# A whole encoder layer on eight cores: the ckv projection moved into the kv norm loop, the dv projection moved ahead of the rotary tables, and the memory cross-attention calls overlapped

## Chip, cores and metric

One Trainium2 chip, all 8 NeuronCores, one launch. Each core computes half of the sequence (1025 query rows) of one of the four batch entries, and nothing is exchanged between cores. The metric is device time in microseconds (us) of the slowest core.

## What is computed

One layer of a bidirectional encoder, in float32 at the edges and bfloat16 inside. Cut to what the change touches:

```python
h = rms_norm(x)                                   # x: (4, 2048, 2048)
z = h @ w_in                                      # split into c_q, c_kv, k_pe, dq, dk, dv, gate_logits
kv = rms_norm(c_kv) @ w_ukv                       # c_kv: 512 wide
k_pe, dk = rope(k_pe), rope(dk)                   # dv has no rope
x = x + (g_a * mla_attention(...) + g_b * diff_attention(dq, dk, dv)) @ w_out
x = x + memory_cross_attention(rms_norm(x), rms_norm(mem))   # mem: 256 tokens, 4 heads of 128
x = x + conv_ffn(rms_norm(x))
out = rms_norm(x)
```

with, for the cross-attention,

```python
sc = einsum('bqhd,bkhd->bhqk', q, k) * 128 ** -0.5
o = einsum('bhqk,bkhd->bqhd', softmax(sc), v)
```

## The kernel before, in words

Activations are kept transposed: features on the 128 partitions, tokens in the free dimension. Key-side tensors have 2048 tokens in four groups of 512 (`KG`), query-side tensors 1025 tokens in three groups of 342, 342 and 341 (`QG`). A projection of 2048 features is 16 matmuls into one PSUM bank per group of tokens, followed by one copy out of the bank on ScalarE (ACT).

**How order and waits come about.** All work is written by hand as a list (`Prog.add`), each engine runs its own entries in that order, and `Prog.emit` turns read and write keys into semaphore waits. The helpers `act` (L341), `tt` (L344), `ts` (L348, L351), `stt` (L355), `vcopy` (L359), `recip` (L362), `mm` (L365) and `dma` (L369) record the operations, so the rows of the profile show a helper's line; the tile names tell the step. SBUF is an arena (`Arena`) with first-fit placement: a buffer that is placed over released ones waits, at its first use, for the last users of every buffer it overlaps (`P.pending`). Where a buffer lands thus decides what it waits for. Weights come through `wload`: a casting DMA of 1 MB (in bfloat16) issued on GpSimd's queue (POOL) into a ring of 3 slots (4 from the mixer output stage on). Activations come by DMAs on SyncE's queue (SP).

**The key side, in program order.**
1. For each of four blocks of 512 tokens: load `xblk` (4 MB, two buffers), then `norm_T`: 16 squares on ACT (`n_sq`), 16 matmuls with a matrix of ones (the sum over features), square root on ACT (`n_rstd`), reciprocal on VectorE (DVE), 16 multiplications on DVE (`hkv<-xblk`). The scratch buffers of a call lie where those of the call before lay.
2. `xblk` is released; the weight slots `wsl`, `ckv32` and `ropet` are placed in its room, so the first weight load waits for the last multiplication.
3. The ckv projection: 4 columns of 128 by 4 groups, 16 matmuls each, copied to `ckv32` on ACT.
4. `rope_tables`: sine and cosine of 2048 positions, a chain of DVE operations on 128x2048, one ACT sine, a second DVE chain, one ACT cosine; then the scalar lambda (`lamc`).
5. `norm_T` over `ckv32` into `ckvn` ("n2").
6. The k_pe projection with rope (4 groups), the dk projection with rope (32 groups), the dv projection (32 double groups of 256 columns). A rope step is: copy by ACT, one matmul with a permutation matrix, three DVE operations.

After that come the query-side tables and norm (`hq`), dq, differential attention (DVE copies and reciprocals per call, matmuls of 341 or 342 columns), the cq projection, MLA attention, the mixer output (`w_o_mla`, `w_o_diff`, gates), `w_out` added to `xres`.

**The cross-attention.** `norm_T` of `xres` into `h2` ("n5"), load of `mem32` (2 MB) and its norm into `memn` ("n6"), projections `qx`, `kx`, `vx`; then 4 heads by 3 groups, 12 calls of `attn_core`. With 256 keys a call has a single pair of key chunks: 2 score matmuls, one exponential on ACT, 4 matmuls (2 with `vx` into bank 6, 2 with ones into bank 7), then on DVE a copy of each bank, a reciprocal and a multiplication into `oc`. `attn_core` looks 2 pairs ahead inside one call, and never across calls. The projection of `oc` and the gated convolution FFN follow.

Of the kernel before, what the change touches and what calls it, by code (L numbers as in the profile page):

```python
# [285 lines left out]
def _build_body(nc, P, stop_after):  # L286
# [208 lines left out]
    bankc = {"i": 0}  # L495

    def nbank(lst):
        b = lst[bankc["i"] % len(lst)]
        bankc["i"] += 1
        return b  # L500

    for blk2 in range(2):
        wk, wv = wload(w_in[:, C_CKV + blk2 * 256:C_CKV + (blk2 + 1) * 256], KC, 256)
        for cl in range(2):
            cc = blk2 * 2 + cl
            for g, (c0, n) in enumerate(KG):
                bank = nbank([2, 3, 4, 5])
# [20 lines left out]


    norm_T(lambda kc, c0, n: ckv32[:, kc, c0:c0 + n], lambda kc, gi: ("ckv32", kc, gi),  # L530
           lambda kc, c0, n: ckvn[:, kc, c0:c0 + n], lambda kc, gi: ("ckvn", kc, gi),
           4, KG[:int(os.environ.get("NG", "4"))], CS_GKV, 512, "n2", [0, 1])
    checkpoint(21, [("ckvn", ckvn)])
    A.release("ckv32")
# [28 lines left out]
    checkpoint(23, [("ckvn", ckvn), ("kpe", kpe), ("dk", dk)])  # L563
    for cb in range(4):
        wk, wv = wload(w_in[:, C_DV + cb * 256:C_DV + (cb + 1) * 256], KC, 256)
        for tp in range(8):
            bank = nbank([2, 3, 4, 5])
            for sub in range(2):
                tc = tp * 2 + sub
                for kc in range(KC):  # L570
                    mm(ps[:, bank, sub * 256:(sub + 1) * 256], hkv[:, kc, tc * 128:(tc + 1) * 128], wv[:, kc, :],
                       kc == 0, kc == KC - 1, [wk, ("hkv", tc // 4, kc)], bank)
            act(dv[:, tp * 2:tp * 2 + 2, cb * 256:(cb + 1) * 256],
                ps[:, bank, :].rearrange("p (a b) -> p a b", a=2), AF.Copy, [PSK(bank)], [("dv", tp, cb)])
# [328 lines left out]
    for h in range(4):  # L903
        for g, (c0, n) in enumerate(QG):
            def after(O, ok, rs, rsk, h=h, g=g, c0=c0, n=n):
                tt(oc[:, h, c0:c0 + n], O, rs, ALU.mult, [ok, rsk], [("oc", h, g)])

            attn_core(
                abufs, 2, n,
                [(lambda kc, h=h: kx[:, h, kc * 128:(kc + 1) * 128],  # L910
                  (qx[:, h, c0:c0 + n], [("qx", h, g)]),
                  lambda kc, h=h: [("kx", h)])],
# [142 lines left out]
```

How the kernel before makes its waits and increments, by code:

```python
            def run(engh, e):  # L167
                waited = {}
                for op in prog.by_eng[e]:
                    for d in sorted(op.deps):
                        p = prog.ops[d]
                        if p.is_dma:
                            key, val, sem = ("d", p.dma_sem), p.dma_val, dsem[p.dma_sem]
                        else:
                            key, val, sem = ("e", p.eng), p.cnt, esem[p.eng]
                        if waited.get(key, 0) >= val:
                            continue
                        engh.wait_ge(sem, val)
                        waited[key] = val
                        if _DBG_EMIT:
                            print("  [%s] op%d wait %s >= %d" % (e, op.id, key, val))
                    if _DBG_EMIT:
                        print("[%s] op%d %s sig=%s cnt=%d dma=%s" % (e, op.id, "none" if op.fn is None else "", op.sig, op.cnt, op.dma_sem if op.is_dma else ""))
                    if op.fn is None:
                        continue
                    ins = op.fn(engh)
                    if op.is_dma:
                        ins.then_inc(dsem[op.dma_sem], 16)
                    elif op.sig:
                        ins.then_inc(esem[e], 1)
```

## Time and profile before

| | us |
|---|---|
| median of 2 runs | 3269.01 (3267.99 to 3270.02) |
| the profiled execution | 3279.52 |
| its span on the slowest core (core 4) | 3278.0 |
| spans of the 8 cores | 3244.4 to 3278.0 |

Busy on core 4: TensorE (PE) 83% of the span, DVE 42%, ACT 29%, GpSimd 8%. Times in rows of the trace are microseconds from the start of the span of core 4; a matmul group's busy time ends at a modelled end. The granted clock is TensorE's: 1.00 is 2.4 GHz, 0.50 is 1.2 GHz. DMA sizes are of what is written.

### The profile page before, as it was taken

Reading aid. Unit: us, or ns where it says so; the run is one execution under the profiler, and the core shown is the slowest. Engines: PE = TensorE matmul, PEld = TensorE weight load, DVE = VectorE, ACT = ScalarE, POOL = GpSimd, SP = SyncE. Lnnn points to the kernel's source line nnn. Section 1 sums busy time; section 2 is a strip of 40 time slices with the busy share of each in tenths; the row PEclk is TensorE's granted clock in tenths of the full one; section 3 lists DMA queues with packets and bytes.
Section 4 is the critical chain, followed back from the end, with each engine's and each line's share of the span. In section 5 each row is a group of like instructions: output and inputs, shape, how many; then the busy total and the mean of one; then the engine's idle time right before and its main releaser. Section 6 shows DMA issues by size and latency. Waiting matters only on the chain.

```text
span 3278.0 us, 45996 instructions; the slowest of 8 cores (3244.4 to 3278.0 us)
## 1 busy us (share of the span) xinstructions
PE 2715.2 (83%) x17543; PEld 1688.3 (52%) x17568; DVE 1363.3 (42%) x1813; ACT 953.6 (29%) x1639; POOL 264.3 (8%) x212
## 2 busy tenths in 40 slices
PE   3568891777777768999799998868999999999994
PEld 0223580444444434565466665444666666666662
DVE  4454204444444443333222221567543544544534
ACT  4131112145665634555211110313211211201212
POOL 0000000000000000000000010001211211211210
PEclk7789995988998988999899999878999999999996
DMA  7422234100000031010366678425766866867753
GB/s 221 44 26 26 27 40 107 29 1 1 1 1 1 1 41 15 9 12 4 41 76 78 78 115 143 70 37 55 74 78 69 78 75 68 78 78 69 75 71 103
DMA packets 375332, 181.40 MB, mean 55 GB/s; under 512 B 190032, under 2 KB 362448, under 8 KB 374992
## 3 DMA queue, kind: packets, MB, share of 16 engines
q0 software_dynamic: 353664, 131.94, 36.6%
q1 hardware_dynamic: 21456, 46.52, 4.8%
q8 instruction: 147, 2.41, 0.3%
q14 instruction: 65, 0.53, 0.1%
HBM read 301.97 MB, written 8.40 MB: 95 GB/s over the span
## 4 chain that ended last, share of the span: by engine, by line
PE 75%; DVE 12%; DMA 5%; ACT 3%; issue 3%; DVEq 0%; another core or an unknown queue 0%; ACTq 0%; POOL 0%; SPq 0%; POOLq 0%
PE ps L365 75%; DVE ssb L362 3%; DVE n_rstd L362 2%; DMA wsl<-w_in 2%; DMA wsl<-w_out 1%; ACT ropet L341 1%; DMA xblk<-xkvT 1%; DVE hkv L355 1%; DMA xqb<-xqT 1%; DVE h L355 1%; DVE hq L355 1%; DVE xres L355 1%; DVE ssb L359 1%; ACT n_sq L341 1%; ACT pT L341 1%
## 5 line engine op out<-in xcount | busy, mean ns | idle before, releaser
L365 PE MATMUL ps<-h,wsl 128*128 128x342 bf16 (+1 forms) x4416 | 652.4, 309 | 4.5 <-DVE h L355 3.8
L365 PEld LDWEIGHTS ps<-h,wsl 128*128 128x128 bf16 x4416 | 429.4, 97 | 226.6 <-issue 11.6
L341 ACT ACTIVATE pT<-ps 128x684 bf16<-128x684 f32 (+1 forms) x588 | 420.1, 741 | 264.5 <-PE ps L365 242.4
L365 PE MATMUL ps<-pT,ones 128*128 128x342 bf16 (+1 forms) x1176 | 366.0, 320 | 0.0
L365 PE MATMUL ps<-hq,wsl 128*128 128x342 bf16 (+1 forms) x2112 | 332.0, 311 | 35.4 <-DMA wsl<-w_in 35.4
L365 PE MATMUL ps<-aT,wsl 128*128 128x342 bf16 (+1 forms) x2112 | 316.9, 313 | 17.4 <-DVE aT L344 17.4
L341 ACT ACTIVATE ubuf<-ps 128x342 f32<-128x342 f32 (+1 forms) x264 | 120.3, 456 | 714.5 <-PE ps L365 714.5
L344 DVE TENSOR_TENSOR xres<-ps,xres 128x342 f32<-128x342 f32 (+1 forms) x288 | 147.3, 514 | 321.7 <-PE ps L365 304.7
L365 PEld LDWEIGHTS ps<-hq,wsl 128*128 128x128 bf16 x2112 | 206.4, 98 | 140.5 <-issue 36.3
L365 PEld LDWEIGHTS ps<-aT,wsl 128*128 128x128 bf16 x2112 | 207.8, 98 | 125.9 <-issue 18.7
L365 PE MATMUL ps<-n_sq,ones 128*128 128x342 bf16 (+3 forms) x299 | 110.4, 414 | 187.6 <-ACT n_sq L341 160.8
L365 PE MATMUL ps<-pT,dv 128*128 128x342 bf16 (+1 forms) x768 | 241.4, 324 | 17.3 <-ACT pT L341 16.7
L355 DVE SCALAR_TENSOR_TENSOR cbuf<-ubuf,cst,cbuf 128x1025 f32<-128x1025 f32 x176 | 226.5, 1287 | 18.7 <-DVE cbuf L355 0.5
L365 PE MATMUL ps<-dqm,dk 128*128 128x342 bf16 (+1 forms) x768 | 173.6, 331 | 54.8 <-DVE dqm L359 46.9
L359 DVE COPY osb<-ps 128x342 f32<-128x342 f32 (+1 forms) x84 | 43.1, 513 | 417.7 <-PE ps L365 417.7
L365 PE MATMUL ps<-hkv,wsl 128*128 128x512 bf16 (+1 forms) x817 | 187.7, 384 | 34.1 <-DMA wsl<-w_in 32.2
L362 DVE RECIPROCAL ssb<-ssb 128x342 f32<-128x342 f32 (+1 forms) x84 | 192.4, 2291 | 8.7
L369 POOL DMA_DIRECT2D wsl<-w_up x88 | 135.4, 1539 | 534.4 <-PE ps L365 534.4
L351 DVE TENSOR_SCALAR cbuf<-ubuf,cst 128x1025 f32<-128x1025 f32 x88 | 72.4, 822 | 251.7 <-ACT ubuf L341 251.7
L365 PEld LDWEIGHTS ps<-n_sq,ones 128*128 128x128 bf16 x300 | 30.3, 101 | 267.5 <-issue 266.7
L365 PEld LDWEIGHTS ps<-pT,ones 128*128 128x128 bf16 x1176 | 118.7, 101 | 59.7 <-issue 2.1
L365 PEld LDWEIGHTS ps<-hkv,wsl 128*128 128x128 bf16 (+1 forms) x832 | 82.3, 100 | 128.5 <-issue 38.0
(127 smaller groups left out, 2773.4 us busy)
## 6 DMA issues: line engine op xcount, KB each, us to landing
wsl<-w_up POOLq DMA_DIRECT2D x88, 512.0 KB, 7.1
wsl<-w_in POOLq DMA_DIRECT2D x32, 1024.0 KB, 14.2
wsl<-w_down POOLq DMA_DIRECT2D x32, 704.0 KB, 7.4
xblk<-xkvT SPq DMA_DIRECT2D x4, 4096.0 KB, 17.6
xres<-xqT SPq DMA_DIRECT2D x4, 2050.0 KB, 26.3
outT<-xres SPq DMA_DIRECT2D x4, 2050.0 KB, 21.3
wsl<-w_out POOLq DMA_DIRECT2D x8, 1024.0 KB, 25.1
xqb<-xqT SPq DMA_DIRECT2D x2, 2736.0 KB, 18.3
```

The costliest lines, as they stand in the source:

```text
L341: P.add("scalar", lambda e: e.activation(out=out, in_=in_, func=func, **kw), reads=reads, writes=writes)
L344: P.add("vector", lambda e: e.tensor_tensor(out=out, in0=in0, in1=in1, op=op), reads=reads, writes=writes)
L351: P.add("vector", lambda e: e.tensor_scalar(out=out, in0=in0, scalar1=s1, scalar2=s2, op0=op0, op1=op1), reads=reads, writes=writes)
L355: P.add("vector", lambda e: e.scalar_tensor_tensor(out=out, in0=in0, scalar=scalar, in1=in1, op0=op0, op1=op1), reads=reads, writes=writes)
L359: P.add("vector", lambda e: e.tensor_copy(out=out, in_=in_), reads=reads, writes=writes)
L362: P.add("vector", lambda e: e.reciprocal(out=out, in_=in_), reads=reads, writes=writes)
L365: P.add("tensor", lambda e: e.matmul(out, lhsT=lhsT, rhs=rhs, start=start, stop=stop), reads=reads, writes=[PSK(bank)])
L369: P.add(eng, lambda e: e.dma_start(out=out, in_=in_), reads=reads, writes=writes, dma_sem=sem, is_output=is_output)
```

## The change

The weight slots are placed at the top of the arena before the first norm, and the two ckv weight loads are issued first. Inside the loop over blocks the 64 ckv matmuls of a block and their 4 copies follow its norm. After the loop come n2, then the dv projection, then the rotary tables and lambda, then k_pe and dk. The cross-attention calls share one loop that keeps two calls' scores ahead of the value matmuls.

```diff
     hkv = A.alloc("hkv", [128, KC, T], BF16)
     xblk = A.alloc("xblk", [128, 2, KC, 512], F32)
+    ckv32 = A.alloc("ckv32", [128, 4, T], F32)
+    wstate["wsl"] = A.alloc("wsl", [128, NSLOT, SLOT_ELEMS], BF16, top=True)
+    ckvw = [wload(w_in[:, C_CKV + blk2 * 256:C_CKV + (blk2 + 1) * 256], KC, 256) for blk2 in range(2)]
     for blk in range(4):
...
+        g, (c0, n) = blk, KG[blk]
+        for cc in range(4):
+            wk, wv = ckvw[cc // 2]
+            cl = cc % 2
+            bank = nbank([2, 3, 4, 5])
+            for kc in range(KC):
+                mm(ps[:, bank, 0:n], wv[:, kc, cl * 128:(cl + 1) * 128], hkv[:, kc, c0:c0 + n],
+                   kc == 0, kc == KC - 1, [wk, ("hkv", g, kc)], bank)
+            act(ckv32[:, cc, c0:c0 + n], ps[:, bank, 0:n], AF.Copy, [PSK(bank)], [("ckv32", cc, g)])
     A.release("xblk")
-    ckv32 = A.alloc("ckv32", [128, 4, T], F32)
-    wstate["wsl"] = A.alloc("wsl", [128, NSLOT, SLOT_ELEMS], BF16)
-    rstate["t"] = A.alloc("ropet", [128, int(os.environ.get("RB", "2")), 1280], F32)
...
+    norm_T(lambda kc, c0, n: ckv32[:, kc, c0:c0 + n], lambda kc, gi: ("ckv32", kc, gi),
+           lambda kc, c0, n: ckvn[:, kc, c0:c0 + n], lambda kc, gi: ("ckvn", kc, gi),
+           4, KG, CS_GKV, 512, "n2", [0, 1])
+    A.release("ckv32")
+
+    dv = A.alloc("dv", [128, 16, 1024], BF16)
+    for cb in range(4):
+        wk, wv = wload(w_in[:, C_DV + cb * 256:C_DV + (cb + 1) * 256], KC, 256)
...
     cos_kv, sin_kv = rope_tables(poskv_d, T, "cos_kv", "sin_kv")
...
+    rstate["t"] = A.alloc("ropet", [128, 2, 1280], F32)
     dk = A.alloc("dk", [128, 8, T], BF16)
...
-    for h in range(4):
-        for g, (c0, n) in enumerate(QG):
...
-            attn_core(
...
+    def xs_stage(i):
+        h, g, c0, n = xcalls[i]
+        sp = i % 3
+        for j in range(2):
+            mm(ps[:, 2 * sp + j, 0:n], kx[:, h, j * 128:(j + 1) * 128], qx[:, h, c0:c0 + n], True, True,
+               [("kx", h), ("qx", h, g)], 2 * sp + j)
+        act(pTx[:, sp, :, 0:n], ps[:, 2 * sp:2 * sp + 2, 0:n], AF.Exp, [PSK(2 * sp), PSK(2 * sp + 1)],
+            [("pT", sp)], scale=float(xscale))
+
+    def xpv_stage(i):
...
+        for j in range(2):
+            mm(ps[:, O_BANK, 0:n], vx[:, j, h * 128:(h + 1) * 128], pTx[:, sp, j, 0:n], j == 0, j == 1,
+               [("vx", h), ("pT", sp)], O_BANK)
+            mm(ps[:, SUM_BANK, 0:n], ones[:, :], pTx[:, sp, j, 0:n], j == 0, j == 1, ["ones", ("pT", sp)], SUM_BANK)
+        vcopy(osbx[:, cb, 0:n], ps[:, O_BANK, 0:n], [PSK(O_BANK)], [("osb", cb)])
+        vcopy(ssbx[:, cb, 0:n], ps[:, SUM_BANK, 0:n], [PSK(SUM_BANK)], [("ssb", cb)])
+        recip(ssbx[:, cb, 0:n], ssbx[:, cb, 0:n], [("ssb", cb)], [("ssb", cb)])
+        tt(oc[:, h, c0:c0 + n], osbx[:, cb, 0:n], ssbx[:, cb, 0:n], ALU.mult, [("osb", cb), ("ssb", cb)],
+           [("oc", h, g)])
+
+    for i in range(len(xcalls)):
+        xpend.append(i)
+        xs_stage(i)
+        if len(xpend) > LOOK:
+            xpv_stage(xpend.pop(0))
```

The order on ACT at the start of the program (`n_sq<-xblk` are the squares of a block, `n_rstd` its square root, `ckv` the copies of the ckv projection out of PSUM), before:

```order
L341 ACTIVATE n_sq_50<-xblk_48 128x512 x16
L341 ACTIVATE n_rstd_49<-ps,cst_43 128x512
L341 ACTIVATE n_sq_52<-xblk_48 128x512 x16
L341 ACTIVATE n_rstd_51<-ps,cst_43 128x512
L341 ACTIVATE n_sq_54<-xblk_48 128x512 x16
L341 ACTIVATE n_rstd_53<-ps,cst_43 128x512
L341 ACTIVATE n_sq_56<-xblk_48 128x512 x16
L341 ACTIVATE n_rstd_55<-ps,cst_43 128x512
L341 ACTIVATE ckv_15_57<-ps 128x512 x16
L341 ACTIVATE sin_kv_63<-rt_r_65,cst_43 128x2048
```

and now:

```order
L341 ACTIVATE n_sq_52<-xblk_48 128x512 x16
L341 ACTIVATE n_rstd_51<-ps,cst_43 128x512
L341 ACTIVATE ckv_7_49<-ps 128x512 x4
L341 ACTIVATE n_sq_54<-xblk_48 128x512 x16
L341 ACTIVATE n_rstd_53<-ps,cst_43 128x512
L341 ACTIVATE ckv_7_49<-ps 128x512 x4
L341 ACTIVATE n_sq_56<-xblk_48 128x512 x16
L341 ACTIVATE n_rstd_55<-ps,cst_43 128x512
L341 ACTIVATE ckv_7_49<-ps 128x512 x4
L341 ACTIVATE n_sq_58<-xblk_48 128x512 x16
```

The squares of a block now stand behind the four ckv copies of the block before it. On PE the 64 matmuls of a block stand likewise between two blocks' 16 matmuls with ones. The 32 `dv` copies stand ahead of the sine, where the 16 ckv copies stood.

The order on SP around the load of `mem` (each row with the semaphores it waits for: `es_` an engine's, `ds_` a DMA's), before:

```order
L369 DMA rt_pi_98<-posq 128x1025 [waits ds_2,ds_3,ds_6,es_tensor]
L369 DMA xres_118<-xqT 128x4x1025 [waits ds_9,ds_4,ds_5,ds_8,es_tensor,es_scalar,es_vector]
L369 DMA xres_118<-xqT 128x4x1025 x3
L369 DMA mem_80_122<-memT 128x16x256 [waits ds_7,es_scalar,es_tensor]
L369 DMA outT<-xres_118 128x4x1025 [waits es_vector] x4
```

and now:

```order
L369 DMA rt_pi_98<-posq 128x1025 [waits ds_7,ds_9,es_scalar,es_vector]
L369 DMA xres_118<-xqT 128x4x1025 [waits ds_4,ds_5,ds_8,ds_2,ds_3,ds_6,es_scalar,es_tensor,es_vector]
L369 DMA xres_118<-xqT 128x4x1025 x3
L369 DMA mem_80_122<-memT 128x16x256 [waits es_vector]
L369 DMA outT<-xres_118 128x4x1025 [waits es_vector] x4
```

No line of the diff names these DMAs. The other placements follow from the new first buffers: `mem32` lay over the squares of n5 (`n5_sq`), whose last readers are PE's 16 matmuls with ones, and now lies over the released `n5_rstd`, whose last reader is the last multiplication of n5 on DVE. In the same way the first weight load of the cq stage waited for the last matmul on `dsq` (the end of differential attention) and now waits for the last value matmul (`pT,dv`); the first load of the mixer output stage waited for the last matmul with ones of MLA attention and now waits for the last score matmul (`qp,kpe`). All other waits behind the key side are the same or are met by earlier ones.

The order on PE at the first cross-attention calls (`qx,kx` are score matmuls, `pT,vx` and `pT,ones` those on the exponentials), before:

```order
L365 MATMUL ps<-qx_126,kx_127 128x342 x2
L365 MATMUL ps<-pT_130,vx_128 128x342
L365 MATMUL ps<-pT_130,ones_45 128x342
L365 MATMUL ps<-pT_130,vx_128 128x342
L365 MATMUL ps<-pT_130,ones_45 128x342
L365 MATMUL ps<-qx_126,kx_127 128x342 x2
```

and now:

```order
L365 MATMUL ps<-qx_126,kx_127 128x342 x4
L365 MATMUL ps<-qx_126,kx_127 128x341 x2
L365 MATMUL ps<-pT_130,vx_128 128x342
L365 MATMUL ps<-pT_130,ones_45 128x342
L365 MATMUL ps<-pT_130,vx_128 128x342
L365 MATMUL ps<-pT_130,ones_45 128x342
L365 MATMUL ps<-qx_126,kx_127 128x342 x2
```

Three calls' scores now stand ahead of the first value matmul, and the order on DVE is the same as before.

## Rows read from the trace of the kernel before

**Rows 1.** Page, part 4: the chain that ended last, by engine.
```profile
PE 75%; DVE 12%; DMA 5%; ACT 3%; issue 3%; DVEq 0%; another core or an unknown queue 0%; ACTq 0%; POOL 0%; SPq 0%; POOLq 0%
```

**Rows 2.** Timeline, 0 to 190 us: start, us, engine, line, op, out<-in, count [idle<-releaser].
```profile
21.03 8.42 ACT L341 ACTIVATE n_sq<-xblk 128x512 bf16<-128x512 f32 x16
...
34.33 10.69 DVE L355 SCALAR_TENSOR_TENSOR hkv<-xblk,cst,n_rstd 128x512 bf16<-128x512 f32 x16
...
101.88 4.11 POOL L369 DMA_DIRECT2D wsl<-w_in  x3 [99.62 <-DVE hkv L355]
...
118.51 57.22 PE L365 MATMUL ps<-hkv,wsl 128*128 128x512 bf16 x251 [32.22 <-DMA wsl<-w_in]
...
175.83 0.60 ACT L341 ACTIVATE ckv<-ps 128x512 f32<-128x512 f32 x1 [2.86 <-PE ps L365]
```

**Rows 3.** Timeline, 190 to 200 us.
```profile
193.29 2.17 ACT L341 ACTIVATE n_sq<-ckv 128x512 bf16<-128x512 f32 x4
...
196.27 1.28 ACT L341 ACT_TABLE_LOAD   x1 [0.81 <-PE ps L365]
```

**Rows 4.** Timeline, 206 to 230 us.
```profile
208.16 5.00 PE L365 MATMUL ps<-hkv,wsl 128*64 128x512 bf16 x16
...
214.30 3.64 PE L365 MATMUL ps<-hkv,wsl 128*64 128x512 bf16 x16
...
219.07 3.64 PE L365 MATMUL ps<-hkv,wsl 128*64 128x512 bf16 x16
220.14 2.74 DVE L355 SCALAR_TENSOR_TENSOR ckvn<-ckv,cst,n_rstd 128x512 bf16<-128x512 f32 x4
```

**Rows 5.** The chain in order of time, 229 to 497 us: start, us, what.
```profile
229.66 3.42 PE ps L365 x15
...
378.88 112.18 PE ps L365 x1025
491.12 5.57 DMA rt_pi<-posq
```

**Rows 6.** DMA queues, 1970 to 1977 us: packets, MB, share of 16 engines' time.
```profile
q1 hardware_dynamic: 446, 1.77, 78.6%
q0 software_dynamic: 446, 0.23, 26.2%
```

**Rows 7.** Timeline, 1166 to 1188 us.
```profile
1166.39 0.31 PE L365 MATMUL ps<-pT,dv 128*128 128x341 bf16 x1
...
1173.19 2.72 POOL L369 DMA_DIRECT2D wsl<-w_in  x2 [560.66 <-PE ps L365]
...
1187.33 7.84 PE L365 MATMUL ps<-hq,wsl 128*128 128x342 bf16 x42 [14.69 <-DMA wsl<-w_in]
```

**Rows 8.** Timeline, 1587 to 1590 us.
```profile
1587.36 0.31 PE L365 MATMUL ps<-qp,kpe 128*128 128x341 bf16 x1
...
1589.96 0.88 POOL L369 DMA_DIRECT2D wsl<-w_o_mla  x1 [108.50 <-DVE osb L359]
```

**Rows 9.** Timeline, 2096 to 2139 us.
```profile
2096.97 0.37 SPq L369 DMA_DIRECT2D mem<-memT  x1
...
2106.09 7.84 DVE L355 SCALAR_TENSOR_TENSOR h<-xres,cst,n_rstd 128x341 bf16<-128x341 f32 x16
...
2110.33 28.99 PE L365 MATMUL ps<-h,wsl 128*128 128x342 bf16 x192
```

**Rows 10.** Timeline, 2161 to 2167 us (the cross-attention calls).
```profile
2161.56 0.51 DVE L359 COPY osb<-ps 128x342 f32<-128x342 f32 x1
...
2162.59 2.29 DVE L362 RECIPROCAL ssb<-ssb 128x342 f32<-128x342 f32 x1
...
2165.42 0.51 DVE L359 COPY osb<-ps 128x341 f32<-128x341 f32 x1
...
2166.18 0.45 PE L365 MATMUL ps<-pT,vx 128*128 128x342 bf16 x1 [2.63 <-DVE osb L359]
```

**Rows 11.** Windows: busy us (x instructions) by engine, granted PE clock, DMA share, GB/s.
```profile
194.00:208.00 14.00, 8.33 (x16) 1.68 (x16) 9.58 (x8) 11.03 (x19) 0.00 (x0) 0.50 0.00 0
```

More of the change, by code:

```diff
@@ L494, in _build_body @@
     P.add("vector", lambda e: e.memset(kpe[64:128, :], 0.0), writes=[("kpe", "z")])
[L495 to L507, printed above, removed]
+    norm_T(lambda kc, c0, n: ckv32[:, kc, c0:c0 + n], lambda kc, gi: ("ckv32", kc, gi),
+           lambda kc, c0, n: ckvn[:, kc, c0:c0 + n], lambda kc, gi: ("ckvn", kc, gi),
+           4, KG, CS_GKV, 512, "n2", [0, 1])
+    checkpoint(21, [("ckvn", ckvn)])
+    A.release("ckv32")
+    dv = A.alloc("dv", [128, 16, 1024], BF16)
+    for cb in range(4):
+        wk, wv = wload(w_in[:, C_DV + cb * 256:C_DV + (cb + 1) * 256], KC, 256)
+        for tp in range(8):
+            bank = nbank([2, 3, 4, 5])
+            for sub in range(2):
+                tc = tp * 2 + sub
                 for kc in range(KC):
-                    mm(ps[:, bank, 0:n], wv[:, kc, cl * 128:(cl + 1) * 128], hkv[:, kc, c0:c0 + n],
-                       kc == 0, kc == KC - 1, [wk, ("hkv", g, kc)], bank)
-                act(ckv32[:, cc, c0:c0 + n], ps[:, bank, 0:n], AF.Copy, [PSK(bank)], [("ckv32", cc, g)])
+                    mm(ps[:, bank, sub * 256:(sub + 1) * 256], hkv[:, kc, tc * 128:(tc + 1) * 128], wv[:, kc, :],
+                       kc == 0, kc == KC - 1, [wk, ("hkv", tc // 4, kc)], bank)
+            act(dv[:, tp * 2:tp * 2 + 2, cb * 256:(cb + 1) * 256],
+                ps[:, bank, :].rearrange("p (a b) -> p a b", a=2), AF.Copy, [PSK(bank)], [("dv", tp, cb)])
     cos_kv, sin_kv = rope_tables(poskv_d, T, "cos_kv", "sin_kv")
@@ L527, in _build_body @@
     A.release("lamt")
[L530 to L534, printed above, removed]
+    rstate["t"] = A.alloc("ropet", [128, 2, 1280], F32)
     dk = A.alloc("dk", [128, 8, T], BF16)
-    dv = A.alloc("dv", [128, 16, 1024], BF16)
     wk, wv = wload(w_in[:, C_KPE:C_KPE + 64], KC, 64)
@@ L561, in _build_body @@
                      dk[:, h, c0:c0 + n], ("dk", h, g))
[L563 to L574, printed above, removed]
     checkpoint(2, [("ckvn", ckvn), ("kpe", kpe), ("dk", dk), ("dv", dv)])
@@ L902, in _build_body @@
             [PSK(bank)], [("vx", h)])
-    for h in range(4):
-        for g, (c0, n) in enumerate(QG):
-            def after(O, ok, rs, rsk, h=h, g=g, c0=c0, n=n):
-                tt(oc[:, h, c0:c0 + n], O, rs, ALU.mult, [ok, rsk], [("oc", h, g)])
-            attn_core(
[L909 to L912, printed above, removed]
-                lambda kc, h=h: (vx[:, kc, h * 128:(h + 1) * 128], [("vx", h)]),
-                128.0 ** -0.5, after)
+    pTx, osbx, ssbx = abufs
+    xcalls = [(h, g, c0, n) for h in range(4) for g, (c0, n) in enumerate(QG)]
+    xscale = 128.0 ** -0.5
+    def xs_stage(i):
[7 more added lines that the diff above has]
+    def xpv_stage(i):
+        h, g, c0, n = xcalls[i]
+        sp = i % 3
+        cb = i % 2
+        for j in range(2):
[7 more added lines that the diff above has]
+           [("oc", h, g)])
+    xpend = []
+    for i in range(len(xcalls)):
[3 more added lines that the diff above has]
+            xpv_stage(xpend.pop(0))
+    while xpend:
+        xpv_stage(xpend.pop(0))
     proj_add(lambda jb: wload(w_co[:, jb * 256:(jb + 1) * 256], 4, 256), 4, oc,
```

7 lines of the change are left out of this document (5 added, 2 removed).

## Prediction

> **What bounds the kernel now.** I read the page first. The chain that ended last is TensorE (PE) for 75%, DVE for 12%, DMA for 5% [rows 1]: mostly dense matmuls, with stretches in which PE waits. The change adds and removes no matmul, so it can only touch those stretches. I read three in the timeline. (1) The front: the first squares start at 21.03, when the first 4 MB block has landed and a table is loaded; a block takes until the end of its 16 multiplications, 34.33 + 10.69 = 45.02; the first weight load is issued at 101.88, after the last block's multiplications; the ckv projection starts at 118.51, with 32.2 us of idle PE ahead of it, and takes 57.22, to 175.73 [rows 2]. (2) From there PE waits for sine, cosine and lambda until the squares of n2 start at 193.29 [rows 3], and starts k_pe at 208.16 [rows 4]. (3) The cross-attention: one call is 2165.42 - 2161.56 = 3.86 us from DVE's copy to DVE's next copy, and PE's value matmuls wait there for DVE's copy [rows 10]. DVE is what bounds that stretch, 2.29 of the 3.86 being the reciprocal.
>
> **Term 1, the front to the end of ckv: +1.1.** Three weight loads (two ckv, the first of dv, whose slot is also free) now go out at the start, beside the first block. Where both DMA queues had work, they moved the same number of packets, 446 each in 7 us, and the weight queue's cost 26.2% of the engines' time, 1.83 us for 0.23 MB [rows 6]. A weight load is 1.05 MB, so 1.05 / 0.23 x 1.83 = 8.4 us; a block of 2048 runs of 2 KB has as many packets as one weight load, and lands 8.4 later: squares start at 29.4. The bounds: 0, if the first block is served first, and 3 x 8.4 = 25.2, if all three loads are. I take one load, by the even packet counts.
>
> The Trainium skill, DMA: Bandwidth & Descriptors, section on queues, rings and completion order, says that a DMA engine takes turns between the queues that have work, a packet at a time. By it, too, the early weight loads cost the first block time; the even counts agree with it, and no row shows it for 2 KB packets.
>
> ACT's squares of a block now stand behind the four ckv copies of the block before, so the blocks no longer overlap: each one is a chain. Squares to last multiplication, 45.02 - 21.03 = 24.0 [rows 2]. During the multiplications PE does the first 16 matmuls in their pace, the last 0.5 after. Then 48 dense matmuls: a copy stood every 2.86 + 0.60 = 3.46 us at full clock [rows 2], so 3 x 3.46 = 10.4. PE's clock: after an idle stretch, PE ran the n2 matmuls at a granted 0.50 (1.2 GHz), 8.33 us busy of 14 [rows 11], and the next 16 dense matmuls took 5.00 against 3.64 later [rows 4]; the 57.22 for 16 groups are 1.9 more than 16 x 3.46. I take 1.5 per block for such a start, bounds 0 and 10.4 (all 48 at half clock). The last copy is 0.6. Sum 37.0 per block. The fourth block's squares start at 29.4 + 3 x 37.0 = 140.4, and PE ends ckv at 140.4 + 24.0 + 0.5 + 10.4 + 1.5 = 176.8, against 175.73. The later blocks' loads have 37 us, and the first one had landed before 21.03, so they are hidden; the exposed weight load, 118.51 - 101.88 = 16.6, is gone and the 57.22 us of ckv are mostly paid inside the chain.
>
> **Term 2, n2 straight after ckv: -18.1.** Before, 208.16 - 175.73 = 32.4 from the last ckv matmul to k_pe. Now: 0.7 for the last copy, then the n2 stretch 208.16 - 193.29 = 14.9 less a table load of 1.28 [rows 3], which the sine and the exponential had caused: 14.3. DVE ends ckvn 222.9 - 193.29 - 1.3 = 28.3 after the squares, at 205.8; the first dv copy must wait for that, since dv lies over n2's scratch. PE has four banks, 3.5 us each (112.18 for 32 groups [rows 5]), from 191.1 to 206.6 with a slow start: no stall.
>
> **Term 3, dv starts on a slow clock: +1.5** (bounds 0 and 2).
>
> **Term 4, the tables' stall comes back ahead of k_pe: +13.1.** ACT runs in order, and the sine stands behind the 32 dv copies as it stood behind the 16 ckv copies. The chain sine, DVE, cosine, lambda is the same 193.29 - 175.73 = 17.6 after the last matmul; its first DVE half was hidden before, too. Before k_pe's first rope copy all of this must be done. One k_pe group fits under it. From the end of dv to the first dk group: 17.6 + 1.1 (copy and rope matmul: 214.30 - 213.16) + 3 groups of 4.77 (219.07 - 214.30) + 1.4 slow start = 34.4, against 208.16 to about 229.45 (229.66 is the second of 16 records) = 21.3 [rows 4, 5]. If the stall were hidden: -16 from this.
>
> **Term 5, dk ends the key side: -0.9.** The query DMAs wait for the last matmul on hkv (491.12 [rows 5]); the last rope matmul now comes after it. The front in all: 1.1 - 18.1 + 1.5 + 13.1 - 0.9 = **-3.3**.
>
> **Term 6, placements elsewhere.** The cq weight load is released by the last value matmul, 1166.39 + 0.31, not by the norm of the last head; it was issued at 1173.19, and PE waited 14.69 for it [rows 7]. With a lag of 0.5 (my guess, 0 to 1) it goes at 1167.2: **-6.0**. Behind it the cq copies wait for the cosine, with six banks to cover that. The first mixer load goes at 1587.67 + 0.5 instead of 1589.96 [rows 8]: **-1.8**. Against this, `mem32` waited for n5's squares: issued at 2096.97, PE went on to the qx matmuls at 2110.33, 13.4 later. Now it waits for n5's last multiplication, 2106.09 + 7.84 = 2113.93 [rows 9], and n6's matmuls stand ahead of qx in PE's order. PE starts qx at 2127.3: **+17.0**, bounds 16 and 19 (a slower clock after 25 us of waiting). If something hid the load, 0. memn itself is ready long before kx needs it.
>
> **Term 7, cross-attention calls overlapped: 0.** Scores come earlier, but each call's value matmuls need banks 6 and 7, which DVE empties; DVE has the same instructions in the same order and has no gap between calls [rows 10]. Bounds: -2 (head and tail) and +1.
>
> **Sum.** -3.3 - 6.0 - 1.8 + 17.0 + 0 = +5.9. On the profiled execution, 3279.5 becomes 3285.4; that one lay 10.5 above the median, and I carry the difference over: 3269.0 + 5.9 = **3275**.
>
> **Rivals.**
> - A, the front stays at 1.2 GHz after the multiplications: 4 x (10.4 - 1.5) = +35.6, 3311. For: the n2 stretch at 0.50 while PE was 60% busy [rows 11]. Against: dense matmuls were soon at full pace, each time [rows 4]. Chance 0.08.
> - B, slower by over 2%: A, and the low clock goes on into dv. Each of its 1024 matmuls takes 0.109 more at half clock, 112 in all: 3423. It decides from 3334 on, that is when A holds and some 220 dv matmuls are slow as well. Against: dv follows n2 and is dense, like the 57.22 stretch. Chance 0.03.
> - C, faster by over 2%: interleaving does what it seems to be for. The first three blocks' ckv fits into the waits, so ckv ends one block's 11.9 after the last multiplication of before, about 101.9: at 114 instead of 177, -63; and a cross-attention call falls from 3.86 to PE's own six matmuls of 0.31, 12 x 2.0 = -24: 3188. For: the 32.2 idle. Against: ACT's order, and DVE's in the calls. Chance 0.02.
> - D, the change to `mem` does nothing, because some other wait hides it: 3258. Chance 0.07.
> - E, the first block is served ahead of the weights: 3275 - 8.4 = 3267 (0.2), or all weights ahead of it, +16.8: 3292 (0.1).
>
> The Trainium skill, Perfetto Trace Analysis, section on optimization strategy, says that interleaving stages with different limits may help; C is what that would give here. The rows speak against it: the stages share ACT's queue.
>
> **How the numbers follow.** My forecast has 0.5; A 0.08, B 0.03, C 0.02, D 0.07, E 0.3. Its value is that of the likeliest, 3275. The range takes in D and both sides of E and leaves A to C out; it ends at 3254 (D less 4 for quick clocks) and 3301 (E late, and 9 for slow starts). 2% is 65 us, about what a measurement of this kernel tells from no change: faster 0.02 (C), slower 0.03 (B), the rest same.
>
> **What would show it.** Right: the first squares at about 29, 37 us from block to block, ckv ending near 177; no idle stretch between ckv and n2, but one of 15 us on PE between the first and second k_pe group; PE reaching cq 6 us after where it would have waited 14.7 (a wait near 14 from an earlier issue); `mem` issued at the end of n5's multiplications and PE waiting some 25 us there; cross-attention calls still 3.86 apart. Wrong: squares of block 2 starting before the ckv copies end, a call under 3.8, a granted clock of 0.50 through the 48 matmuls of a block, or `mem` issued before n5 ends.

## Result and the profile after

| | before | after |
|---|---|---|
| median us | 3268.32 (10 runs) | 3287.24 (11 runs) |
| ratio, 95% interval | | 1.0057 (1.0046 to 1.0067) |
| the profiled execution, its span | 3279.52, 3278.0 | 3289.6, 3287.7 (core 3) |
| spans of the 8 cores | 3244.4 to 3278.0 | 3258.5 to 3287.7 |

The change costs 18.6 us (0.57% of 3268.3). That is inside the range (3254 to 3301) and a real loss, three times the forecast's +5.9. In some executions, whatever the version, the cores of one die or of both are slower; the ratios, and the medians from the experiments on, leave these out, and where a profile has such a die (experiment 7) only the cores 0 to 3 of the other are read. The spans of the cores of one execution differ by 30 us, so I read the stages as means over all eight cores (where the named instruction starts, from each core's rows):

| mean over 8 cores, us | before | after | difference |
|---|---|---|---|
| first squares of block 1 | 21.1 | 33.0 | +11.9 |
| last ckv copy | 173.6 | 181.8 | +8.2 |
| last matmul on `hkv` | 488.5 | 493.0 | +4.5 |
| last value matmul of differential attention | 1160.8 | 1165.1 | +4.3 |
| last cq copy | 1208.7 | 1208.6 | 0.0 |
| last value matmul of MLA attention | 1584.0 | 1584.2 | +0.2 |
| first mixer gate | 1605.7 | 1603.8 | -1.9 |
| last matmul of `w_out` | 2061.6 | 2059.8 | -1.8 |
| first matmul on `memn` | 2126.8 | 2141.7 | +14.9 |
| last value matmul of the cross-attention | 2184.8 | 2199.5 | +14.8 |
| last FFN matmul | 3202.4 | 3217.2 | +14.8 |

So it is made of +4.5 by the end of the key side, -4.3 at cq, -2.1 at the mixer and +16.7 at `mem`: +14.8. (The medians say 18.9; the profiled execution of before had come out 11 above its median, the one of after 2. Averaged over the eight cores and over 11 executions of the changed kernel and 25 of the kernel before, the spans are 3273.4 and 3255.5, which is 17.9; the profiled execution of before had 3259.7 there, 4.2 more than its like.)

**The front.** Core 3 of the changed kernel, timeline, 0 to 190 us (columns as in [rows 2]):

```profile
35.15 1.28 ACT L341 ACT_TABLE_LOAD   x1 [35.15 <-DMA xblk<-xkvT]
36.45 8.43 ACT L341 ACTIVATE n_sq<-xblk 128x512 bf16<-128x512 f32 x16
...
49.74 10.69 DVE L355 SCALAR_TENSOR_TENSOR hkv<-xblk,cst,n_rstd 128x512 bf16<-128x512 f32 x16
...
50.64 21.63 PE L365 MATMUL ps<-hkv,wsl 128*128 128x512 bf16 x64 [5.25 <-DVE hkv L355]
...
72.86 8.41 ACT L341 ACTIVATE n_sq<-xblk 128x512 bf16<-128x512 f32 x16
...
109.82 8.40 ACT L341 ACTIVATE n_sq<-xblk 128x512 bf16<-128x512 f32 x16
...
147.07 8.40 ACT L341 ACTIVATE n_sq<-xblk 128x512 bf16<-128x512 f32 x16
...
161.24 22.64 PE L365 MATMUL ps<-hkv,wsl 128*128 128x512 bf16 x64 [5.24 <-DVE hkv L355]
```

Against [rows 2], the first squares begin at 36.45 instead of 21.03. Then each block is a chain: its squares stand behind the last ckv copy of the block before: 36.4, 37.0 and 37.25 us from squares to squares. The 57.22 us of dense ckv matmuls are no longer one piece; 64 at a time take 21.6 to 22.6 us, 10.7 of that beside DVE's multiplications. The granted clock there (windows of core 3, columns as in [rows 11]):

```profile
52.00:60.00 8.00, 7.07 (x13) 1.29 (x13) 8.00 (x13) 0.00 (x0) 0.00 (x0) 0.50 0.36 51
60.00:64.00 4.00, 3.92 (x13) 1.40 (x13) 0.43 (x1) 0.60 (x1) 0.00 (x0) 0.68 0.37 99
64.00:72.00 8.00, 8.00 (x39) 3.54 (x37) 0.00 (x0) 1.19 (x2) 0.00 (x0) 1.00 1.04 391
```

During the multiplications PE has 0.50 of its clock (1.2 GHz), in the 4 us after it 0.68, then 1.00 (2.4 GHz).

**From ckv to k_pe.** Timeline of core 3, 190 to 216 us:

```profile
197.72 14.80 PE L365 MATMUL ps<-wsl,hkv 128*128 128x256 bf16 x128
...
212.71 2.07 ACT L341 ACTIVATE dv<-ps 128x512 bf16<-128x512 f32 x4 [14.00 <-DVE ckvn L355]
...
213.45 2.78 PE L365 MATMUL ps<-wsl,hkv 128*128 128x256 bf16 x24 [0.93 <-ACT dv L341]
```

dv starts 13.8 after PE's last ckv matmul (161.24 + 22.64 = 183.88), where before 32.4 lay between ckv and k_pe. The dv copies wait for DVE's ckvn until 212.71, and PE loses 0.93 to that. Timeline, 308 to 332 us:

```profile
311.36 3.64 PE L365 MATMUL ps<-hkv,wsl 128*64 128x512 bf16 x16
...
313.43 2.00 ACT L341 ACTIVATE sin_kv<-rt_r,cst 128x2048 f32<-128x2048 f32 x1
...
325.66 1.91 ACT L341 ACTIVATE cos_kv<-rt_r 128x2048 f32<-128x2048 f32 x1 [10.22 <-DVE rt_r L351]
...
329.71 0.60 PE L365 MATMUL ps<-ropet,cmat 64*64 64x512 bf16 x1 [14.71 <-DVE lamc L348]
```

PE has one k_pe group, then nothing for 14.71 us, until sine, DVE's second chain, cosine and lambda are through. It is the same stall that [rows 3] had between ckv and n2.

**cq.** Timeline of core 4, 1160 to 1210 us:

```profile
1162.35 0.31 PE L365 MATMUL ps<-pT,dv 128*128 128x341 bf16 x1
...
1163.21 2.29 POOL L369 DMA_DIRECT2D wsl<-w_in  x2 [554.61 <-PE ps L365]
...
1173.44 15.54 PE L365 MATMUL ps<-hq,wsl 128*128 128x342 bf16 x96 [4.83 <-DMA wsl<-w_in]
...
1191.47 14.13 PE L365 MATMUL ps<-hq,wsl 128*128 128x342 bf16 x96 [2.49 <-ACT cq L341]
```

The weight load goes 0.55 us after the end of the last value matmul, and PE waits 4.83 for it, where [rows 7] had 14.69 after an issue 6.5 behind that matmul. Over the eight cores PE's wait lay between 9.99 and 14.69 before (mean 11.57) and lies between 4.12 and 8.46 now (mean 5.57): -6.0. But after 96 matmuls PE stands again, 2.49 here, until ACT, which was waiting with the cosine, has copied a bank. Six cores show that second wait, 0.60 to 2.67, which is 1.7 on the mean of eight: -6.0 + 1.7 = -4.3.

**`mem`.** Timeline, 2096 to 2160 us:

```profile
2101.49 7.83 DVE L355 SCALAR_TENSOR_TENSOR h<-xres,cst,n_rstd 128x341 bf16<-128x341 f32 x16
2109.40 0.37 SPq L369 DMA_DIRECT2D mem<-memT  x1
...
2117.87 4.97 PE L365 MATMUL ps<-n_sq,ones 128*128 128x256 bf16 x16 [25.46 <-ACT n_sq L341]
...
2122.72 28.81 PE L365 MATMUL ps<-h,wsl 128*128 128x342 bf16 x192
```

The load is issued at the end of n5's multiplications (2101.49 + 7.83 = 2109.32), and n6's matmuls with ones, ahead of qx in PE's order, keep PE idle for 25.46 us. In [rows 9] the load went out 9.1 before these multiplications began, and qx followed 13.4 after it.

**Cross-attention.** Timeline, 2168 to 2178 us:

```profile
2169.05 0.51 DVE L359 COPY osb<-ps 128x342 f32<-128x342 f32 x1 [37.26 <-PE ps L365]
...
2172.91 0.51 DVE L359 COPY osb<-ps 128x342 f32<-128x342 f32 x1
...
2173.57 0.30 PE L365 MATMUL ps<-pT,vx 128*128 128x341 bf16 x1 [2.55 <-DVE osb L359]
```

2172.91 - 2169.05 = 3.86 from copy to copy, the same as in [rows 10], and PE still waits 2.55 for DVE's copy.

### The profile page after: what moved, and what is told of

Same layout as the page of the kernel before. It is cut to its first block, busy times and chain, and to the rows that moved or that the text cites. A ratio compares the mean times of both kernels' runs of the same rounds, so it can differ in the third digit from the quotient of the medians.

```text
span 3287.7 us, 46075 instructions; the slowest of 8 cores (3258.5 to 3287.7 us)
## 1 busy us (share of the span) xinstructions
PE 2750.8 (84%) x17568; PEld 1691.2 (51%) x17568; DVE 1364.1 (41%) x1813; ACT 951.3 (29%) x1638; POOL 263.0 (8%) x212
## 3 DMA queue, kind: packets, MB, share of 16 engines
q0 software_dynamic: 353664, 131.94, 35.8%
## 4 chain that ended last, share of the span: by engine, by line
PE 76%; DVE 12%; DMA 4%; ACT 4%; issue 3%; DVEq 0%; ACTq 0%; POOL 0%; SPq 0%; POOLq 0%
PE ps L365 76%; DVE ssb L362 3%; DVE n_rstd L362 2%; DMA wsl<-w_out 1%; DVE h L355 1%; ACT n_sq L341 1%; ACT ropet L341 1%; DMA xblk<-xkvT 1%; DMA wsl<-w_in 1%; DVE hq L355 1%; DVE xres L355 1%; DMA xqb<-xqT 1%; DVE ssb L359 1%; ACT pT L341 1%; DVE dtmp L355 0%
## 5 line engine op out<-in xcount | busy, mean ns | idle before, releaser
L344 DVE TENSOR_TENSOR xres<-ps,xres 128x342 f32<-128x342 f32 (+1 forms) x288 | 147.5, 514 | 322.9 <-PE ps L365 320.1
L365 PE MATMUL ps<-pT,dv 128*128 128x342 bf16 (+1 forms) x768 | 241.5, 324 | 17.1 <-ACT pT L341 16.7
L365 PE MATMUL ps<-hkv,wsl 128*128 128x512 bf16 (+1 forms) x832 | 217.2, 407 | 25.6 <-DVE hkv L355 21.0
L362 DVE RECIPROCAL n_rstd<-n_rstd 128x342 f32<-128x342 f32 (+3 forms) x24 | 62.9, 2619 | 229.5 <-ACT n_rstd L341 229.5
## 6 DMA issues: line engine op xcount, KB each, us to landing
xqb<-xqT SPq DMA_DIRECT2D x2, 2736.0 KB, 16.7
```

The lines of the kernel that those rows point to most:

```text
L344: P.add("vector", lambda e: e.tensor_tensor(out=out, in0=in0, in1=in1, op=op), reads=reads, writes=writes)
L362: P.add("vector", lambda e: e.reciprocal(out=out, in_=in_), reads=reads, writes=writes)
L365: P.add("tensor", lambda e: e.matmul(out, lhsT=lhsT, rhs=rhs, start=start, stop=stop), reads=reads, writes=[PSK(bank)])
```

## Experiments

The profile can place the loss but not say what a cure would give back, why the first block is 3 us later than even turns explain, or whether the stages that waited are tied to anything else. Ratios are to the kernel before, with 95% intervals. Times are compared with the changed kernel's 3287.24, differences of stages are means over eight cores unless a core is named, and the diffs are shortened.

**1. `mem` back under its old release.** A buffer of 4.1 KB per partition ahead of `mem32` moves it off `n5_rstd`.

```diff
+    A.alloc("pad5", [128, Q], F32)
     mem32 = A.alloc("mem32", ...)
```

> The changed kernel, with a filler of 4160 bytes per partition placed ahead of mem32, so that mem32 no longer lies over n5_rstd and its load waits for n5's squares again, as before. Theory of placement (the trace of the changed kernel has its cores 16.7 us later at the first memn matmul than at the last w_out matmul, against before): the mem load is issued some 12 to 17 us ahead of the end of n5's multiplications, the stretch from the last w_out matmul to the first memn matmul falls by 16 to 17, and the device time by the same: about 3270, a ratio to before of 1.000 to 1.001. Rival, the load was hidden and the late cores are late for the front alone: the time stays near 3287, ratio 1.005 to 1.006. Rival of my own sum: if it falls by 17 the remaining difference to before should be the front's, 0 to +5.

3270.77 (9 executions), ratio 0.9997 (0.9973 to 1.0021); 16.5 less than the changed kernel. Timeline of core 3, 2068 to 2125 us:

```profile
2079.67 0.37 SPq L369 DMA_DIRECT2D mem<-memT  x1
...
2088.01 5.01 ACT L341 ACTIVATE n_sq<-mem 128x256 bf16<-128x256 f32 x16 [7.78 <-DMA mem<-memT]
...
2093.43 28.83 PE L365 MATMUL ps<-h,wsl 128*128 128x342 bf16 x192
```

Squares of n6 at 2088.01 and qx at 2093.43, 13.8 after the issue; from the last `w_out` matmul to the first on `memn` the changed kernel loses 15.5 us against this one. One line of allocation is worth 16.5 of the 18.9.

**2. Weights after the first block.** The two ckv weight loads, and the dv load behind them in their queue, wait until the first block has landed.

```diff
+        if blk == 0:
+            ckvw = [wload(..., x0) for b2 in range(2)]   # x0: the block's load
```

> The changed kernel, but the two ckv weight loads (and with them the dv load behind them on the same queue) wait until the first block of x has landed. Theory of contention: the squares start at 21 on all cores, as before, instead of at 29 to 30 on four cores and at 36 to 37 on the other four; the block to block period stays 36 to 38; the ckv copies end 8 to 15 earlier than in the changed kernel, less up to 3 if the first weights now come late for the first block's matmuls. Device time 3273 to 3280, ratio 1.0015 to 1.0035. Rival, the first block lands late for a reason that has nothing to do with the weight loads (the cores' common start, HBM): squares still start at 29 to 36 and the time stays near 3287.

3279.84 (6 executions), ratio 1.0033 (1.0021 to 1.0046), 7.4 less than the changed kernel. The first squares come at 20.8 to 21.7 on all cores, so without the weights beside it nothing of the +11.9 is left. But the last ckv copy gains only 4.4 (177.3), not the 8 to 15 expected. Cores 6 and 7 ran their ckv matmuls at a lower clock in this execution (last section); the other six alone have 170.6 to 183.1, mean 175.8, a gain of 6.0. Core 6, timeline:

```profile
44.89 10.22 PE L365 MATMUL ps<-hkv,wsl 128*128 128x512 bf16 x32 [14.29 <-DMA wsl<-w_in]
...
59.08 9.87 PE L365 MATMUL ps<-hkv,wsl 128*128 128x512 bf16 x32 [3.96 <-DMA wsl<-w_in]
```

Now PE waits for the weights, 14.29 us for the first load and 3.96 for the second, while the second block is being loaded. On the six cores the first block takes 37.8 to 50.5 us from squares to squares, where the changed kernel has 36.4 to 37.7. The wait has changed its place: of 11.8 gained at the squares 6.0 are left on these cores at the end of ckv.

**3. One weight load beside the first block.** Only the first ckv load goes out early, the other two wait for the block.

```diff
+    w0c = wload(w_in[:, C_CKV:C_CKV + 256], KC, 256)
...
+            ckvw = [w0c, wload(w_in[:, C_CKV + 256:C_CKV + 512], KC, 256, x0)]
```

> The changed kernel with only the first ckv weight load beside the first block; the second ckv load and the first dv load wait until the block has landed. With all three beside it the first squares began at 29.0 to 30.0 on four cores and at 36.3 to 36.7 on the other four, with none at 20.8 to 21.7. Theory (the block pays for as many packets of the weight queue as it has itself, that is for one load): first squares at 29 to 30 on all eight cores, as on the quicker four. Rival (on four cores packets of the second and third load pass as well): then, with those gone, the four later cores come down from 36.5 to 29 or 30 and the others stay; the two differ only if cores stay at 36.5, which would say that one load alone can cost 15 us. The dense multiplications of the first block start at once, since its weight is there, and the second ckv load (issued after the block's landing, some 9 us alone) is there by the third ckv copy: blocks 37 apart, ckv last near 176 to 177, as in the prediction.

One execution only (3285.88). The first squares are at 28.8 to 37.0, mean 32.5, where 29 to 30 on all cores was expected, and core 1 has 37.0 with a single weight load. How much the first squares vary by themselves is seen in the seven profiles that have all three loads ahead (the changed kernel and experiments 1, 6, 7, 8 and 9): their means are 31.7 to 34.8, 33.5 together. The second and third load thus cost the block nothing beyond that spread, as the prediction had it; but a block with one load beside it can still come up to 16 us late, which the even turns didn't account for.

**4. The second block after the first.** The packet counts of the DMA queues gave the next idea (packets, MB, share of 16 engines). Core 3 of before, until its first block had landed:

```profile
q1 hardware_dynamic: 2451, 4.92, 86.0%
```

and of the changed kernel:

```profile
q1 hardware_dynamic: 3303, 6.66, 63.9%
q0 software_dynamic: 2691, 1.36, 35.6%
```

and core 1 of experiment 3, the latest one there:

```profile
q1 hardware_dynamic: 3716, 7.51, 69.0%
q0 software_dynamic: 2164, 1.09, 28.6%
```

The first block and the constants are 2048 + 128 packets of q1. Before, 2451 had gone when the block landed; now 3303, over half of the second block as well, and 3716 in experiment 3 beside a single weight load. That later cores have moved more packets doesn't say yet which of the two causes the other; holding the second block back does.

```diff
-        dma("sync", xblk[:, xb], ...)
+        P.add("sync", ..., extra_deps=(x0,) if blk == 1 else ())
```

> The changed kernel with the second block's load issued only when the first block has landed; the three weight loads stay beside the first block. In the changed kernel the loads' queue had moved 3303 packets when the first block had landed on core 3 (35.15), though the block and the constants before it are 2176; before, 2417 at 19.90. Theory (packets of the second block, queued behind the first, pass on some of the DMA engines before the last packets of the first do, and cost the first block time beside the weights): first squares at 28 to 31 on all eight cores, none near 36, ckv last about 3 to 7 lower on the mean than the 181.8 of the changed kernel, time 3280 to 3284. Rival (one engine is late with the first block whatever the others do): first squares stay at 29 to 37, with the mean near 33, and the time at 3287.

First squares at 29.0 to 30.7 on seven cores and 32.5 on one, mean 30.1; last ckv copy 178.9, 2.9 lower, just short of the 3 expected. The queues of core 3 until the landing:

```profile
q0 software_dynamic: 3386, 1.72, 52.3%
q1 hardware_dynamic: 2208, 4.42, 50.4%
```

2208 packets, nearly the block's own. No core comes at 35 us any more, and the mean lies below all seven of the profiles with both in flight (31.7 to 34.8). So the second block's packets cost the first one time. The size is less certain: 9.0 of the +11.9 are left, 2.9 go; against the seven profiles' mean of 33.5 it is 3.4. The device time doesn't show it: two executions have 3284.57 and 3287.12 (3280 to 3284 expected; no interval), and the last FFN matmul comes at 3218.7, 1.5 later than in the changed kernel.

**5. The overlapped calls alone.** The kernel before with the new loop of cross-attention calls and nothing else of the change.

```diff
-    for h in range(4): ... attn_core(...)
+    for i in range(len(xcalls)): ...
```

> The kernel before with the new cross-attention loop alone; its buffers lie where they lay before. Theory that DVE bounds the calls: 3.86 us from one osb copy to the next, as before; from the first to the last pT,vx matmul 40 to 41 us as before; time 3266 to 3271, ratio 0.999 to 1.001. Rival, the calls are bound by the chain score, exponential, value: the period falls towards 2 to 3 us, 10 to 20 us less in all, ratio 0.994 to 0.997. Rival, the loop costs something (exponentials in a row, later scores): ratio above 1.002.

3268.42 (10 executions), ratio 1.0007 (0.9989 to 1.0025). From the first value matmul to the last it takes 40.6 us, 40.7 before. Core 0, timeline, 2140 to 2160 us:

```profile
2148.70 0.50 DVE L359 COPY osb<-ps 128x342 f32<-128x342 f32 x1
...
2149.73 2.29 DVE L362 RECIPROCAL ssb<-ssb 128x342 f32<-128x342 f32 x1
...
2152.12 0.52 DVE L344 TENSOR_TENSOR oc<-osb,ssb 128x342 bf16<-128x342 f32 x1
```

Copy, copy, reciprocal, multiplication follow on DVE without a gap.

**6. The calls without their reciprocal**, serial (with the loop of the kernel before) and overlapped, on the changed kernel. This part of the computation is left out, so only the times are of use.

```diff
-        recip(ssbx[:, cb, 0:n], ssbx[:, cb, 0:n], ...)
```

Serial:

> The changed kernel with the cross-attention calls of before (one call after the other), and with the reciprocal of those 12 calls left out, so that DVE has 2 copies and one multiplication per call. Theory that DVE bounds the calls in both forms: without 2.3 to 2.4 us of reciprocal the serial form is bound by its chain of score, exponential and value matmuls, which the first two calls of before show at 2159.01 - 2156.99 = 2.0 us: a period of 2.0 to 2.2. Rival, DVE was not the bound: the period stays near 3.86.

Overlapped:

> The changed kernel (calls overlapped) with the reciprocal of the 12 cross-attention calls left out. Theory: now the overlap is worth something, since DVE has room: the period is DVE's own 1.45 to 1.6 us or the banks' hand-over, below the serial form's by 0.4 to 0.6 a call. Rival, the overlap cannot help even then (banks 6 and 7 are single, PE waits for the copies): both forms have the same period.

Serial, core 0, timeline (copies of two calls):

```profile
2170.01 0.51 DVE L359 COPY osb<-ps 128x341 f32<-128x341 f32 x1 [1.30 <-PE ps L365]
...
2172.86 0.51 DVE L359 COPY osb<-ps 128x342 f32<-128x342 f32 x1 [1.29 <-PE ps L365]
```

and overlapped:

```profile
2168.88 0.51 DVE L359 COPY osb<-ps 128x342 f32<-128x342 f32 x1
...
2170.52 0.51 DVE L359 COPY osb<-ps 128x341 f32<-128x341 f32 x1
```

2.85 against 1.64 us per call; from the first value matmul to the last 31.5 and 18.3 us. With the reciprocal both are 3.86. The overlap is worth 1.2 us per call, but only after DVE's 2.29 are gone. Both periods missed what was expected (2.0 to 2.2 and 1.45 to 1.6), the serial one by far, and PE's clock is part of it: the serial calls of core 0 ran at a granted 0.50 (1.2 GHz) from 2170 to 2180 us, the overlapped ones at 1.00 (2.4 GHz). The runs don't separate what the overlap gives by itself from what the clock gives.

**7. The rotary tables inside the dv loop.** The sine is emitted before the third of the four dv columns, the cosine before the fourth.

```diff
+    tabs = rope_tables_staged(...); cos_kv, sin_kv = next(tabs)
     for cb in range(4):
+        if cb in (2, 3):
+            next(tabs)
```

> The changed kernel, with the key-side rotary tables cut in three and laid into the dv projection: the DMA and first DVE chain ahead of it, the sine and second DVE chain after its second quarter, the cosine after its third; the lambda stays behind dv. Theory that ACT's order makes the stall ahead of k_pe: of the 17 us from the last dv matmul to k_pe's first rope copy only the lambda's exponential with its table loads (2 to 3 us) and the copy are left, dk ends 12 to 16 earlier, ratio to before 1.001 to 1.002 (3272 to 3275). Rival, the stall is DVE's own chain or the wait for the positions: it stays at 10 or more. Rival, the sine in between holds up the dv copies: dv grows by 3 or more and eats the gain.

3270.80 (8 executions), ratio 1.0017 (0.9994 to 1.0039), 16.4 less than the changed kernel. Core 3, timeline, 300 to 312 us:

```profile
304.67 3.64 PE L365 MATMUL ps<-hkv,wsl 128*64 128x512 bf16 x16
...
309.44 2.78 PE L365 MATMUL ps<-hkv,wsl 128*64 128x512 bf16 x12
```

The second k_pe group starts 4.77 after the first, the pace of [rows 4], so the stall is gone. On cores 0 to 3 the last `hkv` matmul comes at 474.1 instead of 492.9, 18.8 earlier, 2.0 of it by the end of ckv; the other 16.8 are a little more than the 12 to 16 expected.

**8. The ckv matmuls one block later.** The 64 matmuls and 4 copies of block b are emitted after the norm of block b + 1.

```diff
-        (matmuls and copies of blk)
+        if blk > 0:
+            ckv_block(blk - 1)
+    ckv_block(3)
```

> The changed kernel, but the ckv matmuls and copies of a block stand one block later in the program: norm 0, norm 1, ckv 0, norm 2, ckv 1, norm 3, ckv 2, ckv 3. Theory that the order on ACT and PE makes each block a chain of 37 us: the blocks overlap again, the squares of blocks 2 and 3 are bound by their loads (about 77 and 93), the last multiplication ends near 116 and ckv ends at 128 to 135 instead of 184; the rest is unchanged; time 3230 to 3238, ratio to before 0.988 to 0.991. Rival, the loads with the weights among them bound the front: ckv ends at 145 or later, ratio above 0.993. Rival, the order was not the cause: ckv still ends near 180.

3240.50 (3 executions), ratio 0.9903 (0.9882 to 0.9924), 46.7 less than the changed kernel (3230 to 3238 expected). The last ckv copy is at 136.2 instead of 181.8 (128 to 135 expected), and the last FFN matmul comes 47.0 earlier. Core 3, timeline, 0 to 140 us:

```profile
36.91 8.43 ACT L341 ACTIVATE n_sq<-xblk 128x512 bf16<-128x512 f32 x16
...
53.35 8.43 ACT L341 ACTIVATE n_sq<-xblk 128x512 bf16<-128x512 f32 x16 [6.71 <-DMA xblk<-xkvT]
...
62.16 13.97 PE L365 MATMUL ps<-hkv,wsl 128*128 128x512 bf16 x64
...
77.42 8.42 ACT L341 ACTIVATE n_sq<-xblk 128x512 bf16<-128x512 f32 x16 [0.59 <-DMA xblk<-xkvT]
...
100.77 8.41 ACT L341 ACTIVATE n_sq<-xblk 128x512 bf16<-128x512 f32 x16
...
109.53 27.79 PE L365 MATMUL ps<-hkv,wsl 128*128 128x512 bf16 x128
```

Nothing waits for a norm of its own block any more: the 64 matmuls take 13.97 at full clock while DVE multiplies, and the blocks are 23.35 apart (100.77 - 77.42), which is PE's 16 matmuls with ones in the pace of the squares and the 64. The second block's squares waited 6.71 for their load.

**9. The three together**, 8 + 7 + 1.

> The changed kernel with three repairs together: ckv of a block one block later in the program, the key-side tables laid into the dv projection, and mem32 placed so that its load waits for n5's squares again. If the three are independent, their sizes add: -53 for the front, -13 to -17 for the tables, -15.6 for mem (measured alone, 3287.2 to 3271.7): 3287 - 84 = 3203, between 3196 and 3212, ratio to before 0.978 to 0.983. Rival, one gives back what another gained (a later stage waits for a weight load): above 3215.

3209.37 (4 executions), ratio 0.9802 (0.9781 to 0.9823). The three alone had given 46.7 + 16.4 + 16.5 = 79.6, together they give 77.9, so they hardly touch each other. This version beats both kernels.

**10. The same with the weights after the first block.**

> All three edits at once, and the weight loads only after the first block's landing. In all_three the first squares began at 30.2 to 37.2, the ckv copies of a block are emitted after the next block's squares, and the second block's squares waited 9.8 us for their load (core 3: 30.27 for the first landing, 51.09 for the second). If the weights' place beside the first block is what those waits cost: first squares near 21, the weights there before the first ckv matmuls (about 45 to 50), ckv last earlier by 6 to 11 than the 135.1 of all_three, and the time 3200 to 3205. Rival: the weights then stand beside the second block and delay it by the same 8 to 10 us, so that ckv ends where it did and the time stays 3211 within 3.

3212.43 (4 executions, 3209.70 to 3244.69), ratio 0.9859 (0.9798 to 0.9921): the rival was right. The first squares are at 21.5 instead of 32.3, but the last ckv copy at 139.0 instead of 135.1. Core 3, timeline, 0 to 110 us:

```profile
38.03 8.43 ACT L341 ACTIVATE n_sq<-xblk 128x512 bf16<-128x512 f32 x16 [7.34 <-DMA xblk<-xkvT]
...
76.67 8.42 ACT L341 ACTIVATE n_sq<-xblk 128x512 bf16<-128x512 f32 x16 [15.17 <-DMA xblk<-xkvT]
```

The second and third block's squares wait for their loads, 7.34 and 15.17 us. Up to its third block the front of the shifted version is bound by its transfers, and their order moves the wait about; from there the pace of PE carries it.

## Why the prediction was right in sign and too small

- **Term 1 (+1.1): this step failed in size; measured +8.2.** The chain was as described: 37.0 per block, measured 36.4 to 37.25. Its start was mis-sized. I took 8.4 us for the first block's delay, one weight load by the even packet counts of [rows 6]; it was 11.9 on the mean and 15.4 on core 3. Experiment 3 shows that the second and third load add nothing visible, and experiment 4 what was missing: with the second block's load held back the delay is 9.0. I had counted the second block as hidden because it has 37 us, and did not ask what its packets do to the first. So 3.6 of the 7.1 between the term and the measurement are this. Another 2.2 are that the sum stood on core 4 of before, whose last ckv copy began at 175.8 where the mean is 173.6. The last 1.3 are the chain, 148.8 from the first squares to the last copy (181.8 - 33.0) where my terms give 147.5: some 0.3 per block, in PE's slow start, for which I took 1.5. Core 3, with 147.5, shows none of it; core 2 has 150.0.
- **The Trainium skill, DMA: Bandwidth & Descriptors, section on queues, rings and completion order**, has a DMA engine take turns between the queues that have work. The counts for 2 KB packets now agree: 596 and 598 on core 3 from 18 to 24 us. But up to the landing the counts of the two queues are not even: 3303 and 2691 in the changed kernel, 2208 and 3386 in experiment 4. That my 8.4 from even counts lies so near the 9.0 measured there is therefore in part luck.
- **Terms 2 and 3 (-18.1, +1.5): right in sum.** n2 took 13.8 instead of 14.3. From the first dv matmul to the first of k_pe it is 113.64 us on core 3 (311.36 - 197.72), 1.46 more than the 112.18 of [rows 5]; but 0.93 of that is PE's four banks running out, where I had written that they would not, so the slow start itself was only some 0.5.
- **Term 4 (+13.1): right.** PE waits 14.71 us between the first and second k_pe group, and experiment 7 gets them back without another wait taking their place. On core 3 it is 35.8 from the end of dv to the first dk group (311.36 to 347.20), forecast 34.4: the k_pe group after the wait took 6.28 instead of 3.64, 2.6 for a slow start where I had 1.4.
- **Term 5**: right as far as it can be seen; the front from the end of ckv comes to 4.5 - 8.2 = -3.7, against -18.1 + 1.5 + 13.1 - 0.9 = -4.4.
- **Term 6**: -4.3 at cq (forecast -6.0), -2.1 at the mixer (-1.8), +16.7 at `mem` (+17.0). At cq the load went 6 us earlier and PE's wait for it fell by 6.0, but "with six banks to cover that" was wrong: the banks ran out by up to 2.67 us behind the cosine, 1.7 on the mean. The term that carried the sum was right, and experiment 1 shows it by itself.
- **Term 7 (0): right.** Experiments 5 and 6 show both halves: no gain with the reciprocal, 1.2 us per call without (PE's clock included).
- **Rivals.** A and B fell: 0.50 lasted only as long as the multiplications and was 1.00 some 4 us after. C fell as the rows said, by ACT's order. But it described what experiment 8 then did: ckv at 136 instead of 114, since the transfers and the pace of the blocks set it, and 46.7 us. D fell. Of E a part came true; it was not one of the two orders of service that I had put as alternatives, but a third, in which the next block goes ahead as well.
- **Sum and level.** By stages the forecast was +5.9 and the measurement +14.8, so 8.9 more: 7.1 by term 1 and 1.7 by cq, and the rest cancels within 1 us. The medians are 4 further apart. I had carried the 10.5 that the profiled execution lay above the median over to the changed kernel; its own execution lay 2.4 above. The stage table has the same flaw, as its execution of before was 4.2 above its like on the mean of the cores: stage differences of two single executions are good to a few us only, and where in the program the other 3 to 4 us of the loss lie is open.

## What to carry to other kernels

Interleaving a producer with its consumer block by block helped here only when the consumer of block b was emitted after the producer of block b + 1: each engine takes its list in order, so the direct form makes one chain of both (ckv ends at 181.8), and the same instructions one block later give 136.2. After any change of first allocations, compare what each later load waits for: one buffer that moved onto another's release cost 16.7 us two thousand microseconds further on. And before two calls are overlapped, divide the call by engine: with DVE full in the serial form, overlapping gave nothing here.
